# Gathering and scattering expert rows by index tables in a mixture-of-experts decoder layer

## The chip, the cores and the metric

The kernel runs on one core of one Trainium2 chip. The metric is device time in microseconds of one execution. Engines are named as in the profile: TensorE (PE, its weight loads PEld), VectorE (DVE), ScalarE (ACT), GpSimd (POOL) and SyncE (SP), which issues transfers.

## The reference, cut to what matters

One decoder layer on 1,024 tokens of width 1,024, all in float32: four kinds of attention side by side, then a mixture of 64 experts with two experts per token, then a norm. The change concerns the experts.

```
aff = sigmoid(hf @ router_w)                      # (1024, 64)
sel = aff + router_b
grp = argmax over 8 groups of (sum of the group's two best sel)
e_idx = top_k(where(in_grp, sel, -1e30), 2)       # two experts per token
gate = aff[e_idx] / sum(aff[e_idx])
# the rows of each expert, in token order:
out = (silu(xb @ w_gate[e]) * (xb @ w_up[e])) @ w_down[e]
y[tok] += out * gate
x = x + g_m * y ;  rms_norm(x, norm_final_g)
```

Each expert has w_gate and w_up of 1024 x 512 and w_down of 512 x 1024: 3 x 2 MB, 403 MB for all 64.

## The kernel before

The program is a sequence of blocks; in a block each engine runs its own list, the engines meet by semaphores, and a block ends when all engines are through. The order of work is written out by hand; there is no planner.

*Projection, then attention.* In `attend`, SP loads q, k of one head after the other into double buffers, POOL makes the bias and the values, and TensorE, ScalarE and VectorE work a pipeline over 128-query blocks. POOL also writes zeros: 32 transfers of 512 KB to `slots_out` and one to `slots_in`, seven ahead of a mixer's rounds (L1723, L1728).

*Routing block* (ends at L1122). SP issues weights ahead: gate, up, down of expert 0, gate of expert 1 (L940 to L943). VectorE normalises eight tiles to `xn` (L1011), TensorE turns them and multiplies by the router's weights, and VectorE picks the experts. `hot[p, j, t, e]` is 1 where token (t, p) has e as its j-th expert. Products with a triangle of ones give each row's rank within its expert (L988 to L990, read at L1075). VectorE adds the expert's first row to make `row_slot`, and POOL issues 16 indirect scatters of 128 rows each, so that `slots_in` holds all rows sorted by expert (L957). Meanwhile VectorE makes tables for experts of over 128 rows and `row_out`, where each token will find its results.

*Expert loop.* Two buffers of each kind, `b` 0 and 1. An expert of over 64 rows is done "full" (128 rows), others "half": 64 rows, whose two column halves use the upper and lower partitions. `by_size` reads the count and branches on each engine. TensorE's step n is: gate and up products of n, turn the activations of n-1, turn the rows of n+1, down product of n-1. SP loads gate and up weights of n+2 when the products of n are done, and down weights of n+1 when the down product of n-1 is done:

```
def step(n, b, gu_loads, dn_loads, xe_loads):
    first_products(n, b, gu_loads)
    turn_act(n - 1, 1 - b)
    if xe_loads is not None:
        take_rows(n + 1, 1 - b, xe_loads)
    last_product(n - 1, 1 - b, dn_loads)
```

POOL loads the rows of expert n as two direct transfers of 64 partitions from `slots_in` (`load_rows`, L1347), from the expert's first row on, always 64 or 128 rows long. ScalarE issues the stores of `oe` to `slots_out` likewise (L1377), two per expert; `oe` has one buffer. Rows beyond the expert's count are those of the next expert and are overwritten later, in order.

*Overflow block.* A loop over blocks beyond 128 rows; here its count is zero.

*Last block.* POOL gathers the two result rows of each token, 16 indirect transfers of 512 KB into a ring of three (L1545); VectorE multiplies by the gate and adds to `x1` (L1570, two per tile) and applies the final norm (L1562); SP stores.

Down weights: partition p holds, for each of four chunks k, row k*128+p of w_down, a run of 4 KB; gate and up weights have 16 KB in one run for each partition.

Of the kernel before, what the change touches and what calls it, by code (L numbers as in the profile page):

```python
# [65 lines left out]
IN_ROWS = 2 * T + EB  # L66
NOV_T = 16
NOV = (2 * T - 1) // (EB + 1)
OUT_ROWS = IN_ROWS + NOV * EB
# [36 lines left out]
def build(nc, x, c, ada_w, ada_b, norm_attn_g, norm_moe_g, norm_final_g, w_in, w_out,  # L106
# [10 lines left out]
    slots_in = dram("slots_in", [IN_ROWS, D])  # L117
    moe_rows = dram("moe_rows", [2, D])
    slots_out = dram("slots_out", [OUT_ROWS, D])

    with ctx:
# [8 lines left out]
        then = Chain(nc.gpsimd, sem("s_pool"))  # L130
        bank = ctx.enter_context(nc.psum_tensor("bank", [P, 8, 512], F32))
# [14 lines left out]
        row_slot = sb("row_slot", [P, NT, 2], I32)  # L146
        row_out = sb("row_out", [P, NT, 2], I32)
        starts = sb("starts", [1, NE], I32)
# [24 lines left out]
        zeros = squares  # L173
# [28 lines left out]
        s_zfill = sem("s_zfill")  # L202
# [364 lines left out]
        with nc.Block() as block:  # L567
# [179 lines left out]
        zeros = at_("zeros", [P, D])  # L747
# [4 lines left out]
            first_map=first_map, spare=spare, pool_spare=pool_spare, nil=nil, zeros=zeros, slots_in=slots_in, slots_out=slots_out, s_zfill=s_zfill, y=y, v_tok=v_tok, kc_t=kc_t, vc=vc, nsa_gate=nsa_gate, neg_lam=neg_lam,  # L752
# [123 lines left out]
        wu = [e_("wu0", [P, DC, DF])]  # L876
        wd = [e_("wd0", [P, FC, D])]
        gate_v = exp_w_gate[0].rearrange("e (p k) f -> e p k f", k=DC)
        up_v = exp_w_up[0].rearrange("e (p k) f -> e p k f", k=DC)
        down_v = exp_w_down[0].rearrange("e (k p) d -> e p k d", p=P)  # L880
# [4 lines left out]
        h2_t = r_("h2_t", [P, DC, T])  # L885
        rw = r_("rw", [P, DC, NE])
        rb = r_("rb", [P, NE])
        aff = r_("aff", [P, NT, NE])
# [7 lines left out]
        hot = r_("hot", [P, 2, NT, NE])  # L896
        both = r_("both", [P, NT, NE])
        tiles_before = r_("tiles_before", [P, NT + 1, NE])
        before = r_("before", [P, NT, NE])
        tmp = r_("tmp", [P, NT, NE])  # L900
        iota_e = r_("iota_e", [P, NE])
        iota_g = r_("iota_g", [P, NE])
        steps = r_("steps", [P, 8])
        counts = r_("counts", [P, NE])
        cmp8 = r_("cmp8", [P, NE, 8])
        first = r_("first", [P, NE])
        ov_row = r_("ov_row", [P, NE])
        ovn = r_("ovn", [P, NE])
        ov_end = r_("ov_end", [P, NE])
        ov_base = r_("ov_base", [P, NE])  # L910
        ones_row = r_("ones_row", [P, NE])
        iota_b = r_("iota_b", [1, NOV_T])
        ended = r_("ended", [1, NOV_T, NE])

        begun = h2_t[0:1, 0, :].rearrange("p (b e) -> p b e", e=NE)
        over_f = r_("over_f", [1, 2 * NOV_T + 1])
        rank = r_("rank", [P, NT, 8])
        slot_f = r_("slot_f", [P, NT, 2])
# [12 lines left out]
        s_starts = sem("s_starts")  # L931
        s_scat = sem("s_scat")
        with nc.Block() as block:
            @block.sync
            def _(sp):
                sp.dma_start(rw[:, :, :], router_w.rearrange("(p k) e -> p k e", k=DC)).then_inc(s_ld4, 16)
                sp.dma_start(rb[:, :], router_b.rearrange("(a e) -> a e", a=1).to_broadcast([P, NE])).then_inc(s_ld4, 16)

                sp.dma_start(g_fin[:, :], norm_final_g.rearrange("(a d) -> a d", a=1).to_broadcast([P, D])).then_inc(s_g6, 16)
                sp.dma_start(wg[0][:, :, :], gate_v[0]).then_inc(s_gu[0], 16)  # L940
                sp.dma_start(wu[0][:, :, :], up_v[0]).then_inc(s_gu[0], 16)
                sp.dma_start(wd[0][:, :, :], down_v[0]).then_inc(s_dn[0], 16)
                sp.dma_start(wg[1][:, :, :], gate_v[1]).then_inc(s_gu[1], 16)  # L943

            @block.gpsimd
            def _(pool):
# [5 lines left out]
                pool.memset(ones_row[:, :], 1.0).then_inc(s_iota, 1)  # L952

                pool.wait_ge(s_slot, 1)
# [5 lines left out]
                pool.wait_ge(s_scat, 16 * 2 * NT)  # L960

            @block.tensor
            def _(pe):
                n = 0
                for g in range(2):
# [13 lines left out]
                    for i in range(4):  # L979
                        t = 4 * g + i  # L980
                        for k in range(DC):
                            mm = pe.matmul(bank[:, 2, t * NE:(t + 1) * NE], h2_t[:, k, t * P:(t + 1) * P], rw[:, k, :],
# [9 lines left out]

            @block.scalar
            def _(act):
                for n in range(0, 16, 2):
                    k, g = n % 8, n // 8
                    act.wait_ge(s_tr4, n + 1)
                    act.activation(h2_t[:, k, g * 512:g * 512 + 512], bank[:, 0, :], ACT.Identity, bias=moe_perm[:, 0, k:k + 1],
# [5 lines left out]
            def _(dve):  # L1004
# [11 lines left out]
                for m in range(1, 16, 2):  # L1016
                    k, g = m % 8, m // 8
                    dve.wait_ge(s_tr4, m + 1)
                    dve.tensor_scalar(h2_t[:, k, g * 512:g * 512 + 512], bank[:, 1, :], moe_perm[:, 1, k:k + 1],
# [20 lines left out]
                dve.wait_ge(s_iota, 5)  # L1040
# [13 lines left out]
                for j in range(2):  # L1054
                    link(dve.tensor_tensor(hot[:, j, :, :], wide(iota_e[:, :], [P, NT, NE], "p (a e) -> p a e", a=1),
                                           gidx_f[:, :, j:j + 1].to_broadcast([P, NT, NE]), ALU.is_equal))
                link(dve.memset(tiles_before[:, 0, :], 0.0))
# [5 lines left out]
                def pick(o, table, j):  # L1063

                    link(dve.tensor_tensor(tmp[:, :, :], hot[:, j, :, :], table, ALU.mult))
                    link(dve.reduce_sum(o, tmp[:, :, :], AX_X))

                for j in range(2):
                    pick(rank[:, :, j], aff[:, :, :], j)
                link(dve.tensor_tensor(rank[:, :, 2], rank[:, :, 0], rank[:, :, 1], ALU.add))  # L1070
                link(dve.reciprocal(rank[:, :, 2], rank[:, :, 2]))
                for j in range(2):
                    link(dve.tensor_tensor(row_gate[:, :, j], rank[:, :, j], rank[:, :, 2], ALU.mult))
                dve.wait_ge(s_pre, 1)
                link(dve.tensor_copy(before[:, :, :].rearrange("p t e -> p (t e)"), bank[:, 3, :]))  # L1075
                link(dve.tensor_copy(counts[:, :], bank[:, 4, 0:NE]))

                link(dve.tensor_tensor_scan(first[:, :], ones_row[:, :], counts[:, :], 0.0, ALU.mult, ALU.add))
                link(dve.tensor_tensor(first[:, :], first[:, :], counts[:, :], ALU.subtract))
                dve.tensor_copy(starts[:, :], first[0:1, :]).then_inc(s_starts, 1)  # L1080
                dve.tensor_copy(sizes[:, :], counts[0:1, :]).then_inc(s_starts, 1)
                wide_e = lambda ap: wide(ap, [P, NT, NE], "p (a e) -> p a e", a=1)

                def slots(o, table):
                    for j in range(2):
                        pick(o[:, :, j], table, j)

                link(dve.tensor_tensor(keep[:, :, :], before[:, :, :], wide_e(first[:, :]), ALU.add))
                slots(slot_f, keep[:, :, :])
                link(dve.tensor_copy(row_slot[:, :, :], slot_f[:, :, :]))  # L1090
                dve.sem_inc(s_slot, 1)

                link(dve.tensor_tensor(cmp8[:, :, :], wide(counts[:, :], [P, NE, 8], "p (e a) -> p e a", a=1),
                                       wide(steps[:, :], [P, NE, 8], "p (a s) -> p a s", a=1), ALU.is_gt))
# [873 lines left out]
```

## Time and profile before

| what | value |
|---|---|
| median of 3 runs | 2342.02 us (2334.33 to 2364.62) |
| the profiled execution | 2348.56 us, its span 2346.9 us |
| mean granted TensorE clock | 0.886 |
| busy: TensorE, VectorE, ScalarE, POOL | 1893.2, 851.4, 385.3, 225.6 us |
| HBM read, written | 518.96, 63.77 MB |

Times within the profile start with the first instruction. An engine's busy time is that of its instructions; the DMA share is the mean busy share of the core's 16 DMA engines. A row of a timeline names the start, the length, the engine, the line of the code, what is written and what is read, and in brackets how long the engine was idle before and what ended that. Queue q1 is SP's, q10 ScalarE's, q0 POOL's.

### The profile page before, as it was taken

Reading aid. Unit: us, or ns where it says so; the run is one execution under the profiler, and the core shown is the slowest. Engines: PE = TensorE matmul, PEld = TensorE weight load, DVE = VectorE, ACT = ScalarE, POOL = GpSimd, SP = SyncE. Lnnn points to the kernel's source line nnn. Section 1 sums busy time; section 2 is a strip of 40 time slices with the busy share of each in tenths; the row PEclk is TensorE's granted clock in tenths of the full one; section 3 lists DMA queues with packets and bytes.
Section 4 is the critical chain, followed back from the end, with each engine's and each line's share of the span. In section 5 each row is a group of like instructions: output and inputs, shape, how many; then the busy total and the mean of one; then the engine's idle time right before and its main releaser. Section 6 shows DMA issues by size and latency. Waiting matters only on the chain. (4 is left out here: it accounts for less than half of the span.)

```text
span 2346.9 us, 37111 instructions
## 1 busy us (share of the span) xinstructions
PE 1893.2 (81%) x12207; PEld 1187.0 (51%) x12208; DVE 851.4 (36%) x2089; ACT 385.3 (16%) x961; POOL 225.6 (10%) x339
## 2 busy tenths in 40 slices
PE   4999999489999997986187777887888877988871
PEld 4455579367667785435044444444544544544530
DVE  2211210367535576124623223333233222333335
ACT  1100000067635574101000000000000000000002
POOL 0200000123101220000300000000000000000003
PEclk9999999589669698995589898999899988999995
DMA  6844200234723665003479999999999999999986
GB/s 223 306 159 157 81 36 1 47 85 138 196 57 108 153 146 172 0 12 146 184 281 396 393 398 384 392 400 393 399 399 395 407 398 391 397 377 383 392 353 220
DMA packets 137329, 583.98 MB, mean 249 GB/s; under 512 B 18652, under 2 KB 47444, under 8 KB 120852
## 3 DMA queue, kind: packets, MB, share of 16 engines
q1 hardware_dynamic: 103864, 483.61, 56.4%
q0 software_dynamic: 23136, 80.03, 10.0%
q10 hardware_dynamic: 10240, 19.14, 2.2%
q8 instruction: 56, 0.92, 0.2%
q14 instruction: 33, 0.27, 0.0%
HBM read 518.96 MB, written 63.77 MB: 248 GB/s over the span
## 5 line engine op out<-in xcount | busy, mean ns | idle before, releaser
L1178 PE MATMUL bank<-wg,xe_t 128*64 128x256 f32 x1760 | 255.3, 454 | 136.9 <-DMA wu<-in_exp_w_up 135.3
L1178 PEld LDWEIGHTS bank<-wg,xe_t 128*64 128x64 f32 x1760 | 166.8, 165 | 245.3 <-issue 208.6
L1197 PE MATMUL bank<-wd,act_t 128*64 128x512 f32 x880 | 203.5, 603 | 60.8 <-ACT act_t L1230 60.8
L1208 DVE TENSOR_TENSOR xe_mid<-bank,gain_half 128x512 f32<-128x512 f32 x55 | 38.0, 692 | 562.8 <-PE bank L1162 562.8
L352 PE MATMUL bank<-x,win 128*128 128x512 f32 x480 | 209.2, 593 | 1.9 <-ACT x L389 1.9
L1214 ACT ACTIVATE act_h<-bank 128x256 f32<-128x256 f32 (+1 forms) x64 | 26.5, 414 | 1063.0 <-PE bank L1178 781.1
L1178 PE MATMUL bank<-wu,xe_t 128*64 128x256 f32 x1760 | 200.3, 379 | 0.0
L1178 PEld LDWEIGHTS bank<-wu,xe_t 128*64 128x64 f32 x1760 | 142.6, 137 | 47.3
L1347 POOL DMA_DIRECT2D xe<-slots_in x128 | 67.0, 524 | 1009.2 <-PE bank L1162 995.5
L1834 ACT ACTIVATE probs<-probs,low 128x128 f32<-128x128 f32 (+3 forms) x224 | 148.6, 664 | 40.8 <-DVE low L1892 38.5
L1197 PEld LDWEIGHTS bank<-wd,act_t 128*64 128x64 f32 x880 | 70.1, 138 | 158.8 <-issue 158.8
L352 PEld LDWEIGHTS bank<-x,win 128*128 128x128 f32 x480 | 90.7, 191 | 109.1 <-issue 106.4
L1794 PE MATMUL bank<-ident,probs 128*128 128x128 f32 x788 | 142.2, 301 | 3.5 <-ACT probs_t L1848 3.5
L1814 PE MATMUL bank<-vb,probs_t 128*64 128x64 f32 x3024 | 139.5, 238 | 0.0
L1814 PEld LDWEIGHTS bank<-vb,probs_t 128*64 128x64 f32 x3024 | 111.5, 146 | 37.8 <-issue 36.6
L1777 PE MATMUL bank<-ka,qb 128*128 128x512 f32 (+3 forms) x272 | 115.0, 443 | 19.3 <-DMA neg_slope<-in_neg_slopes 11.0
L1222 DVE RECIPROCAL act_h<-act_h 128x256 f32<-128x256 f32 (+1 forms) x64 | 126.6, 1978 | 2.2
L1848 ACT COPY probs_t<-bank 128x128 f32<-128x128 f32 (+3 forms) x224 | 100.0, 446 | 145.0 <-PE bank L1794 143.9
L793 PE MATMUL bank<-wo,y_t 128*128 128x512 f32 x256 | 110.3, 593 | 1.7 <-DVE y_t L858 0.9
L1794 PEld LDWEIGHTS bank<-ident,probs 128*128 128x128 f32 x788 | 101.4, 156 | 19.9 <-issue 7.0
L369 PE MATMUL bank<-win,x 128*128 128x256 f32 (+4 forms) x640 | 98.7, 317 | 0.0
L1892 DVE CUSTOM_DVE_ANT_0 probs<-bank,bias 128x640 f32<-128x640 f32 (+8 forms) x160 | 98.3, 614 | 0.0
(298 smaller groups left out, 2045.1 us busy)
## 6 DMA issues: line engine op xcount, KB each, us to landing
wg<-in_exp_w_gate SPq DMA_DIRECT2D x64, 2048.0 KB, 18.7
wu<-in_exp_w_up SPq DMA_DIRECT2D x64, 2048.0 KB, 24.7
wd<-in_exp_w_down SPq DMA_DIRECT2D x64, 2048.0 KB, 25.3
ada<-in_ada_w SPq DMA_DIRECT2D x24, 1024.0 KB, 5.9
slots_out<-zeros POOLq DMA_DIRECT2D x32, 512.0 KB, 6.7
qk_rows<-xt POOLq DMA_DIRECT2D x28, 512.0 KB, 3.6
xe<-slots_in POOLq DMA_DIRECT2D x110, 128.0 KB, 6.8
slots_out<-oe ACTq DMA_DIRECT2D x110, 128.0 KB, 7.5
```

What stands on the lines that cost most here:

```text
L352: mm = pe.matmul(bank[:, 4 + i % 2, :], win[:, k, c0:c0 + P], ht[:, k, half * 512:half * 512 + 512], start=(k == 0), stop=(k == DC - 1))
L369: mm = pe.matmul(bank[:, 6 + b, at:at + w], ht[:, k, t * P:(t + 1) * P], win[:, k, c0:c0 + w], start=(k == 0), stop=(k == DC - 1))
L793: mm = pe.matmul(bank[:, 2 + 2 * (t % 2) + half, :], y_t[:, k, t * P:(t + 1) * P], wo[:, k, half * 512:half * 512 + 512], start=(k == 2), ...
L1178: mm = pe.matmul(gate_up[buf][h * HB:(h + 1) * HB, i, 0:DF // 2], rows_of_chunk(k, full), w[:, k, h * DF // 2:(h + 1) * DF // 2], **ends)
L1197: mm = pe.matmul(bank[half * HB:(half + 1) * HB, DOWN, :], flat[:, at:at + HB], w, **ends)
L1222: dve.reciprocal(h, h).then_inc(sems[1], 1)
L1777: mm = pe.matmul(o, qb[b][:, queries], ka[b][:, keys], start=True, stop=m.is_diff)
L1794: mm = pe.transpose(bank[:, 4 + j // 4, j % 4 * P:(j % 4 + 1) * P], probs[:, k % 4, j * P:(j + 1) * P], ident[:, :])
L1814: mm = pe.matmul(bank[q, 6 + i % 2, 0:HD], probs_t[:, i % 2, j, q], vb[b][:, first + j, :], start=(j == 0), stop=(j == nb - 1))
L1834: act.activation(p, p, ACT.Exp, bias=low[:, i:i + 1], scale=-1.0, accum_out=total[:, i:i + 1]).then_inc(s_exp, 1)
L1848: act.copy(probs_t[0:kw, i % 2, 0:min(nb, 4), :].rearrange("p a b -> p (a b)"), bank[0:kw, 4, 0:w]).then_inc(s_cp0, 1)
L1892: dve.tensor_tensor_reduce(out=probs[:, k % 4, 0:w], in0=s, in1=add, scale=-1.0, scalar=neg_sink[:, b:b + 1] if m.is_swa else HUGE, op0=AL ...
```

## The change

`slots_in` and `slots_out` go. `xn` is stored as it is, in token order, to `xn_rows` (eight transfers of 512 KB by POOL as each tile is normalised). Results go to `expert_out`, whose row 2*token+j belongs to the token's j-th expert. In place of sorted rows there are index tables: products of a one-hot of the rank (`slot_hot`) with a one-hot of the expert times a code (`hot_codes`) give for each slot and expert the token (to read) and the result row (to write). A slot without a token gets an index out of bounds. For half experts a second table has half rows: the two halves of a row go to the two halves of the partitions. POOL issues, per expert, one indirect gather and one indirect scatter; ScalarE issues no store. `oe` has two buffers. The zero fills go. The tables for overflow are made in the overflow block, if its count is over zero; the gates and the overflow's experts in the loop, after VectorE's products of expert 0. Up weights of expert 1 are loaded in the routing block.

Down weights: partition q holds rows 2q and 2q+1 of each half, runs of 8 KB; the activations are turned by every second column to fit.

```diff
-        down_v = exp_w_down[0].rearrange("e (k p) d -> e p k d", p=P)
+        down_v = exp_w_down[0].rearrange("e (h q c) d -> e q h (c d)", h=2, c=2)
+        by_pairs = lambda w: w[:, :, :].rearrange("p (h c) d -> p h (c d)", h=2)
...
+                sp.dma_start(wu[1][:, :, :], up_v[1]).then_inc(s_gu[1], 16)
...
-                for t in range(NT):
-                    for j in range(2):
-                        pool.indirect_dma_start(
-                            out=slots_in, out_offset=bass.IndirectOffsetOnAxis(ap=row_slot[:, t, j:j + 1].bitcast(U32), axis=0),
-                            in_=xn[:, t, :], in_offset=None).then_inc(s_scat, 16)
+                for t in range(NT):
+                    pool.wait_ge(s_xn4, t + 1)
+                    pool.dma_start(xn_rows[t * P:(t + 1) * P, :], xn[:, t, :]).then_inc(s_xst, 16)
+                for j in range(2):
+                    pool.wait_ge(s_hot, j + 1)
+                    for c in range(2):
+                        pool.tensor_tensor(hot_codes[:, j * NT:(j + 1) * NT, c, :], hot[:, j, :, :],
+                                           codes[:, j, :, c].rearrange("p (t a) -> p t a", a=1).to_broadcast([P, NT, NE]),
+                                           ALU.mult).then_inc(s_codes, 1)
...
+                for n in range(2 * NT):
+                    mm = pe.matmul(bank[:, 5, 0:2 * NE], slot_hot[:, n, :], hot_codes[:, n, :, :].rearrange("p c e -> p (c e)"),
+                                   start=(n == 0), stop=(n == 2 * NT - 1))
+                pe.matmul(bank[:, 6, 0:2 * NE], twice[:, :, :].rearrange("p h r -> p (h r)"), slot_codes[:, :], start=True, stop=True).then_inc(s_table, 1)
...
+                    for t in range(NT):
+                        last = dve.tensor_scalar(slot_hot[:, j * NT + t, :], iota_r[:, :], rank_f[:, j, t:t + 1], None, ALU.is_equal)
...
-                mm = pe.transpose(bank[:, ACT_T, m * P:(m + 1) * P], act_h[buf][:, m * P:(m + 1) * P], ident[:, :])
+                columns = act_h[buf][:, m // 2 * 2 * P:(m // 2 + 1) * 2 * P].rearrange("p (q c) -> p c q", c=2)[:, m % 2, :]
+                mm = pe.transpose(bank[:, ACT_T, m * P:(m + 1) * P], columns, ident[:, :])
...
+        def table_rows(table, full):
+            return table if full else table.rearrange("t (h n) -> (t h) n", h=2)
+        def gather_rows(pool, index, buf, full, done):
+            rows = table_rows(xn_rows, full)
+            pool.indirect_dma_start(
+                out=xe[buf][:, 0:rows.shape[1]], out_offset=None, in_=rows,
+                in_offset=bass.IndirectOffsetOnAxis(ap=index[:, :].bitcast(U32), axis=0),
+                bounds_check=rows.shape[0] - 1, oob_is_err=False).then_inc(done, 16)
...
+                for i in range(2):
+                    pool.memset(xe[i][:, :], 0.0).then_inc(s_clean, 1)
...
+                def scatter(n, b):
+                    def stage(full):
+                        pool.wait_ge(s_oe_v, n + 2)
+                        idle(pool, 2)
+                        table = idx_full if full else idx_half
+                        pool.tensor_copy(ix_out[b][:, :], table[:, 1, ds(n, 1)]).then_inc(s_ix_out, 1)
+                        pool.wait_ge(s_ix_out, n + 1)
+                        idle(pool, 3)
+                        scatter_rows(pool, ix_out[b], b, full, s_out5[b])
+                    by_size(pool, n, stage)
+                for n in range(3):
+                    gather(n, n % 2)
+                with pool.Fori(0, NE // 2 - 2) as it:
+                    gather(it * 2 + 3, 1)
+                    scatter(it * 2, 0)
+                    gather(it * 2 + 4, 0)
+                    scatter(it * 2 + 1, 1)
...
-                        act.wait_ge(s_out5, n * 32 + 32)
-                        act.wait_ge(s_oe_v, n + 2)
-                        for rows, tile in halves(slots_out, start, full, oe):
-                            act.dma_start(rows, tile).then_inc(s_out5, 16)
...
                 products(0, 0)
+                gates()
...
+                pairs = expert_out.rearrange("(t p j) d -> t p (j d)", p=P, j=2)
+                for t in range(NT):
+                    sp.dma_start(rows_ab[:, t, :, :].rearrange("p j d -> p (j d)"), pairs[t]).then_inc(s_xr[t], 16)
...
-                    for row in range(filled, min(filled + 7 * P, OUT_ROWS), P):
-                        pool.dma_start(slots_out[row:row + P, :], zeros[:, :]).then_inc(s_zfill, 16)
```

`idle` is an operation of one column on POOL. A gather of n waits until the rows of n-2 are turned, as a load did before; rows whose index is out of bounds are to keep what they had.

## Rows read from the trace of the kernel before

**Rows 1.** The page's 40 slices: DMA busy, tenths
```profile
DMA  6844200234723665003479999999999999999986
```

**Rows 2.** Stages: us, busy us (instructions) of each engine, clock, DMA share, GB/s
```profile
1190.00:2280.00 1090.00, 876.16 (x5192) 497.44 (x5192) 346.08 (x441) 51.05 (x126) 63.80 (x122) 0.93 1.01 393
1160.00:1190.00 30.00, 19.30 (x44) 9.15 (x44) 3.69 (x7) 0.49 (x1) 3.21 (x6) 0.69 0.32 106
1050.00:1160.00 110.00, 43.43 (x198) 36.76 (x198) 61.32 (x204) 9.47 (x13) 18.40 (x21) 0.57 0.41 160
```

**Rows 3.** DMA queues, 1190 to 2280 us: packets, MB, share
```profile
q1 hardware_dynamic: 51092, 392.11, 91.1%
q0 software_dynamic: 6368, 18.10, 5.8%
q10 hardware_dynamic: 9920, 18.62, 4.4%
```

**Rows 4.** Timeline of TensorE in the loop: start us, us, line, operation
```profile
1234.21 0.44 PE L1184 MATMUL bank<-ident,act_h 128*128 128x128 f32 x2
...
1240.37 3.67 PE L1178 MATMUL bank<-wg,xe_t 128*64 128x256 f32 x32 [0.41 <-DMA wu<-in_exp_w_up]
...
1247.42 0.44 PE L1184 MATMUL bank<-ident,act_h 128*128 128x128 f32 x2
...
1490.24 7.03 PE L1175 MATMUL bank<-wu,xe_t 128*128 128x512 f32 x16
...
1512.03 7.10 PE L1195 MATMUL bank<-wd,act_t 128*128 128x512 f32 x16 [1.05 <-ACT act_t L1230]
```

**Rows 5.** DMA queues, 1056 to 1066 us, then 2270 to 2279
```profile
q1 hardware_dynamic: 317, 4.04, 100.0%
...
q1 hardware_dynamic: 856, 3.44, 94.8%
```

**Rows 6.** Groups of instructions by form, POOL: busy us, mean ns, idle
```profile
L1739 POOL TENSOR_TENSOR vb<-v_tok,nil 128x512 f32<-128x512 f32 x24 | 24.9, 1037 | 0.0
...
L957 POOL DMA_INDIRECT slots_in<-xn,row_slot x16 | 16.9, 1054 | 85.0 <-DVEq L1091 80.5 <-issue 4.6
L1545 POOL DMA_INDIRECT row_a<-slots_out,row_out x8 | 11.6, 1451 | 78.0 <-PEq L1530 70.8 <-DVE x L1570 6.6 <-issue 0.6
...
L1720 POOL MEMSET zeros<- 128x1024 f32 x1 | 1.0, 962 | 0.1
```

**Rows 7.** DMA issues, whole run: count, KB, us to landing
```profile
ada<-in_ada_w SPq DMA_DIRECT2D x24, 1024.0 KB, 5.9
...
xe<-slots_in POOLq DMA_DIRECT2D x18, 256.0 KB, 8.1
```

**Rows 8.** Timeline of SP and TensorE at the loop's start
```profile
1189.65 0.35 SPq L1266 DMA_DIRECT2D wg<-in_exp_w_gate  x1
...
1207.66 3.67 PE L1178 MATMUL bank<-wg,xe_t 128*64 128x256 f32 x32
```

**Rows 9.** Timeline of the routing stage: TensorE, VectorE, POOL
```profile
1123.85 2.08 PE L988 MATMUL bank<-tiles_before,ones 128*128 128x512 f32 x2 [22.37 <-DVEq L1061]
...
1127.79 0.69 DVE L1075 COPY before<-bank 128x512 f32<-128x512 f32 x1 [0.18 <-PE bank L990]
...
1133.69 1.47 POOL L957 DMA_INDIRECT slots_in<-xn,row_slot  x1 [80.47 <-DVEq L1091]
...
1154.16 0.96 POOL L957 DMA_INDIRECT slots_in<-xn,row_slot  x1 [0.30 <-issue]
...
1167.99 1.97 PE L1162 MATMUL bank<-ident,xe 128*128 128x128 f32 x8 [40.30 <-DMA xe<-slots_in]
```

**Rows 10.** Waits, 565 to 900 us: total, times, longest
```profile
PE bank L1777 <- DMA sink<-in_swa_sinks: 5.9, 2, 3.4
```

**Rows 11.** Timeline of VectorE in the last stage
```profile
2309.03 1.28 DVE L1570 SCALAR_TENSOR_TENSOR x<-row_a,row_gate,x 128x1024 f32<-128x1024 f32 x1 [12.67 <-DMA row_b<-slots_out,row_out]
...
2330.44 1.28 DVE L1570 SCALAR_TENSOR_TENSOR x<-row_a,row_gate,x 128x1024 f32<-128x1024 f32 x1 [1.24 <-DMA row_b<-slots_out,row_out]
```

More of the change, by code:

```diff
@@ L895, in build @@
         keep = r_("keep", [P, NT, NE])
-        hot = r_("hot", [P, 2, NT, NE])
         both = r_("both", [P, NT, NE])
         tiles_before = r_("tiles_before", [P, NT + 1, NE])
-        before = r_("before", [P, NT, NE])
-        tmp = r_("tmp", [P, NT, NE])
         iota_e = r_("iota_e", [P, NE])
         iota_g = r_("iota_g", [P, NE])
[L903 to L918, printed above, removed]
+        twice = r_("twice", [P, 2, HB])
+        half_no = r_("half_no", [P, 1])
+        slot_codes = r_("slot_codes", [P, 2 * NE])
+        pad_full = r_("pad_full", [P, 2 * NE])
+        pad_half = r_("pad_half", [P, 2 * NE])
+        coded_half = r_("coded_half", [P, 2 * NE])
         s_ld4 = sem("s_ld4")
@@ L1080, in _ @@
[L1080 to L1094, printed above, removed]
-                link(dve.reduce_sum(ovn[:, :], cmp8[:, :, :], AX_X))
-                link(dve.tensor_tensor_scan(ov_end[:, :], ones_row[:, :], ovn[:, :], 0.0, ALU.mult, ALU.add))
@@ L1131, in build @@
         act_t = e_("act_t", [P, FC, EB])
-        oe = e_("oe", [EB, D])
+        oe = [e_(f"oe{i}", [EB, D]) for i in range(2)]
+        ix_in = [e_(f"ix_in{i}", [EB, 1], I32) for i in range(2)]
+        pool_idle = e_("pool_idle", [EB, 8])
+        ix_out = [e_(f"ix_out{i}", [EB, 1], I32) for i in range(2)]
+        picked = e_("picked", [P, NT, 3])
+        cmp8 = e_("cmp8", [P, NE, 8])
+        ovn = e_("ovn", [P, NE])
+        ov_end = e_("ov_end", [P, NE])
+        ended = e_("ended", [1, NOV_T, NE])
+        over_f = e_("over_f", [1, NOV_T + 1])
         gain_half = e_("gain_half", [P, DC])
@@ L1151, in build @@
         s_oe_v = sem("s_oe_v")
[L1152 removed]
+        s_out5 = [sem(f"s_out5{i}") for i in range(2)]
+        s_clean = sem("s_clean")
+        s_ix_in = sem("s_ix_in")
+        s_ix_out = sem("s_ix_out")
         gate_up = [bank[:, 2 * i:2 * i + 2, :] for i in range(2)]
@@ new lines, in _ @@
+                    there(dve.reduce_sum(block_no, ov_steps[:, :, :], AX_X))
+                    there(dve.scalar_tensor_tensor(out=inside, in0=block_no, scalar=-float(EB), in1=both_ranks, op0=ALU.mult, op1=ALU.add))
+                    for j in range(2):
+                        there(dve.tensor_tensor(tmp[:, :, :], hot[:, j, :, :], wide(ov_base[:, :], [P, NT, NE], "p (a e) -> p a e", a=1), ALU.mult))
+                        there(dve.reduce_sum(ov_no[:, 2, j, :], tmp[:, :, :], AX_X))
+                    there(dve.tensor_tensor(base_no, base_no, block_no, ALU.add))
```

359 lines of the change are left out of this document (211 added, 148 removed).

## The prediction, made before the change was run

> **What bounds the kernel now.** I read the stages first [rows 1, 2]. Through the expert loop the DMA engines are busy at 101% of 1,090 us and move 393 GB/s, and in the 40 slices the same 9s stand from slice 22 to 38; TensorE is busy for 876 us of that, at a granted clock of 0.93. In the 110 us of routing ahead of it, the DMA share is 0.41, in the 30 us between routing and the loop's steady state 0.32. So there are two kinds of time: a long stretch that costs what its bytes cost, and seams in which DMA waits for a chain of instructions.
>
> The queues of the loop come next [rows 3]. Weights (q1) take 91.1% of 1,090 us for 392.11 MB: 993 us, 2.53 us/MB. Rows read (q0) take 5.8% for 18.10 MB, 63.2 us, 3.49 us/MB; rows written (q10) 4.4% for 18.62 MB, 48.0 us, 2.58 us/MB. The shares add to 101.3%: nearly nothing overlaps, so a microsecond of row traffic taken away should come off the end. TensorE has room. A half step (expert of at most 64 rows; two products of 3.65 us, the transposes, a down product of about the same) with hardly a wait goes from 1234.21 to 1247.42, less 0.41 of waiting 12.8 us [rows 4]; 63 of these are 806 us. A full expert adds 2 x (7.03 - 3.65) = 6.8 us of products and 7.1 - 3.65 = 3.45 us of down product, and eight more of them come after the first one (18 row loads of 256 KB, two each [rows 7]): 82 us. That makes 890 us, against 1,090 of DMA.
>
> **Loop: row traffic.** Removed: 63.2 + 48.0 = 111.2 us of DMA time [rows 3]. It is so much because 64 experts move 128 x 2 KB or 128 x 4 KB each way whether a slot is used or not. Added: by index only slots that hold a token move, 2,048 rows of 4 KB (2 x 1,024 assignments), 8.39 MB each way, some 16.5 MB after the first gathers. Both directions now use q0; at its 3.49 us/MB that is 57.6 us. Bounds: 42.6 us at q10's 2.58, and, if half rows of 2 KB cost as much as whole ones, 99 (nine full experts hold at least 585 of the 2,048 rows, the other 1,463 would move in twice the packets). I take q0's own price, since it is the queue and the kind of address. Gain (111.2 - 57.6)/1.013 = **53 us** (12 to 68).
>
> **Loop: w_down in 8 KB runs.** Half as many packets for 132 MB. Where down weights pass nearly alone (4 KB runs), q1 moves 3.44 MB in 94.8% of 9 us, 403 GB/s; where gate and up weights pass alone (16 KB), 4.04 MB in 10.0 us, 404 [rows 5]. In the clear the run length shows no gain: 0. In the loop q1 makes 395; if the whole shortfall from 404 were the 4 KB runs, 993 - 392.1/0.404 = 22 us would go. I take **10 us**, the loop being the stretch in question but sharing being an equally good cause of its shortfall. The Trainium skill (DMA: Bandwidth & Descriptors, "Why small descriptors are slow (HBM only)") has a fixed overhead of about 3 cycles per packet beside one cycle per 32 bytes; by it 4 KB to 8 KB would give 131 x 2 against 259 cycles, 1.1% of the down third, an estimated 4 us. The rows in the clear are nearer to that than to 22.
>
> The transposes now read every second column of act_h: two (or four) calls a step, 0.44 us today [rows 4]. Nothing in the trace reads TensorE operands at a stride; between 0 and a doubling, 64 x 0.44 = 28 us of TensorE, which lies in the 200 us that it waits for DMA. Cost 0, and 28 us if DMA were no longer the bound.
>
> **Loop: the new POOL order.** Per expert POOL now does one gather, one scatter, two index copies, up to four idles. An indirect issue takes 1.05 us, or 1.45 where VectorE runs wide operations beside it [rows 6]; a small operation about 0.2. With some 2 us of size loads and branches: 2 x (1.5 + 4 x 0.2 + 1) = 6.6 us of a step of 16. POOL waits for outputs(n) before scatter n, and gather n+4 is queued behind that; it is issued at the end of step n+1 and needed in step n+3 after the products, one step and 7 us later, about 23 us. Row loads of a full expert land 8.1 us after issue today [rows 7]. Hidden. Stores leave ACT's queue, so its copies no longer stand behind waits for oe. VectorE gets gates() after products(0): 17 operations that stood in the routing stage, 0.14 to 1.21 us each, 9 us with their gaps. Expert 0's products end at 1189.65 and TensorE wants the rows of expert 2 at 1207.66 [rows 8], 18 us later; VectorE's work till then is some 7 us of products(0), 9 of gates() and 1.4 of take_rows(2). It fits by half a microsecond, and beyond it TensorE waits for DMA anyway. 0.
>
> **Seam ahead of the loop.** Now: the ranks are read at 1127.79, 16 scatters are issued from 1133.69 to 1155.1, drain, and expert 0's rows are there at 1168.0 [rows 9]. After: the ranks' two halves are 0.69 + 0.69 us plus eight comparisons of 128 columns, about 0.15 each (512 columns take 0.43), 2.7 us each, from 1127.8 to 1133.2. TensorE follows with 16 products of 128 columns; at the clock of this stage 512 columns took 2.08 us in both passes, so 0.52 each, 8.3 us from 1130.4 to 1138.8. Then one copy, one more product, four small operations: about 1141. POOL's hot_codes (4 x 1.04 us [rows 6] from 1120) are done by then, and so are the eight stores of xn, which follow the norms. The stage ends some 20 us earlier. In the loop's first instructions POOL adds two fills of 0.96 us, an index copy, idles, and an indirect in place of a direct issue: +3 us. First rows: 1151, **17 us earlier** (12 to 22). The weight stream restarts when expert 0's products end (SP at 1189.65 [rows 8]), so it moves by the same. w_up of expert 1, loaded earlier now, ran in an idle gap already: 0.
>
> **Attention.** 32 fills of 512 KB leave POOL's queue, 0.54 us each, and 16.8 MB leave the DMA engines. TensorE waited there 5.9 us for loads that were under way beside fills [rows 10], and what else waited for POOL's late bias may double it: 0 to 12, **5 us**.
>
> **End.** Gathers (first sum at 2309.03, then three waits of VectorE of up to 1.24 us, together 3) become eight plain 1 MB loads issued at once [rows 11]. The 1 MB loads of ada_w landed in 5.9 us [rows 7], so the first sum starts about 2307.5; 1.5 + 3 = **4.5 us**. VectorE's 3.9 us a tile is then late next, the loads coming every 2.6 us. Between loop and end, ACT's copy moves up 2 us, and the last scatter lands 2 us later than a direct store: 0.
>
> **Sum.** 53 + 10 + 17 + 5 + 4.5 = 89.5 us. The profiled execution took 2348.56 (span 2346.9), so 2259; the median of the runs shown is 6.5 lower: **2252 us**, 3.8% faster.
>
> **Rivals.** *Unused slots still move.* If an index out of bounds costs its bytes, 36.7 MB at 3.49 us/MB is 128 us in place of 57.6: 70 us less gain, 2322. For it: no index of the trace is out of bounds, so none shows what one costs. Against: xe is filled with zeros first, which has a point only where rows are left unwritten. *Rows ride in gaps.* If the weights alone set the rate, the 53 us go and 2305 stays. Against: the shares add to 101.3%; for: 395 GB/s of weights under sharing against 403 alone. *Slower: each of the 64 x 2 x 128 = 16,384 index slots costs a 4 KB packet's time,* in the expert loop, on the DMA engines: 3.49 us/MB x 4.1 KB = 14.3 ns, 234 us instead of 57.6, 177 us more: 2429. It decides for slower by over 2% once row traffic passes 57.6 + 89 + 47 = 194 us. Against: today's q0 price already holds pieces of 2 KB, in every half expert [rows 3]. A rule of the Trainium skill against this change (same page, "SWDGE vs HWDGE vs iDMA"): GpSimd writes these descriptors into SBUF and VectorE's two-port mode locks it out. The rows of 1.05 against 1.45 us agree [rows 6]; by it POOL pays up to 1 us more for each of 128 transfers, which decides only if a step's POOL work passes 16 us, so it belongs with the slower cases.
>
> **How the numbers follow.** Forecast 0.70, unused slots 0.15, gaps 0.10, slower 0.05. 2% (47 us) is about what a measurement tells from no change. Low end: all bounds on the good side, 68 + 22 + 22 + 12 + 6 = 130 from 2342, 2212. High end: 2310, which takes in the gaps and leaves out 0.20. The forecast's own range is 2212 to 2293 (row traffic at its dear end, 41 us). Faster by over 2% (below 2295): 0.70 and half of the gaps, 0.75; within 2%: 0.20; slower 0.05.
>
> **What would show it.** q0 about 16.5 MB and no q10 in the loop; loop about 1,027 us with DMA still at 100%; first rows of expert 0 landing some 17 us sooner after the counts; TensorE's waits in the loop still ended by weights. It is wrong if q0 carries 33 MB or more, if its time per MB is far over 3.5 us, if transposes of xe wait for DMA, or if the DMA share falls below 0.97 in the loop.

## The result and the profile after

The kernel after takes 2207.09 us, median of 4 runs (2200.07 to 2214.91), against 2339.72 us for the kernel before in the same series: a ratio of 0.9414 (of the mean times; the two medians alone give 0.9433), 95% interval 0.9338 to 0.949. That is 5.9% less, where 3.8% had been forecast, and just below the low end of the range, 2212. The profiled execution took 2210.61 us, its span 2208.8 us. One run of all that follow counts as slow, being over 1.5% above the fastest of its kernel: the longest of after_wd_split (2927.69 us; its other three took 2847 to 2888), which its ratio leaves out, but not its median and its profile.

The 138 us between the two spans, stage by stage, from the first and last instructions of each stage in the two traces:

| stage | before | after | difference | forecast |
|---|---|---|---|---|
| start to the router's first load (SP) | 1051.7 | 1042.1 | -9.5 | -5 |
| from there to the transposes of expert 0's rows | 116.3 | 98.6 | -17.8 | -17 |
| these transposes to ScalarE's first exponential | 21.5 | 20.3 | -1.2 | 0 |
| first to last exponential ("the stream") | 1089.9 | 988.7 | -101.2 | -63 |
| last exponential to ScalarE's small copy that opens the overflow block | 21.3 | 17.6 | -3.7 | 0 |
| from there to the end (the last block) | 46.2 | 41.5 | -4.7 | -4.5 |

The rows of the page and of the stages that answer to [rows 1, 2]; first the 40 slices of DMA, then three windows with busy time, clock, DMA share and GB/s.

```profile
DMA  6855210223533145301509999999999999999995
```
```profile
1162.00:2150.00 988.00, 854.27 (x5192) 496.47 (x5192) 353.25 (x457) 50.74 (x125) 191.19 (x490) 0.96 0.99 413
1135.00:1162.00 27.00, 18.11 (x44) 8.72 (x44) 3.21 (x4) 0.60 (x1) 4.96 (x13) 0.75 0.07 21
1042.00:1135.00 93.00, 49.78 (x232) 42.56 (x232) 50.06 (x190) 8.10 (x10) 18.28 (x28) 0.60 0.42 167
```

Over the loop DMA is still nearly always busy (0.99), at 413 GB/s in place of 393 (not everywhere: see the run with all slots); the 27 us ahead of it are still a seam, with a DMA share of 0.07, as up weights of expert 1 are loaded by then. The queues of that stretch answer to [rows 3]: packets, MB, share of 16 engines.

```profile
q1 hardware_dynamic: 34949, 391.88, 94.8%
q0 software_dynamic: 10927, 16.21, 4.4%
```

Two prices matter here. Rows cost 4.4% of 988 us for 16.21 MB, 2.68 us/MB, where 3.49 had been taken over. And the weights, whose bytes did not change, cost 94.8% of 988 us for 391.88 MB, 2.39 us/MB instead of 2.53. On 392 MB that is some 55 us, of which the forecast held 10. This is what the experiments had to explain.

TensorE's half step [rows 4], the groups of POOL [rows 6], the start of the weight stream [rows 8], the routing stage [rows 9] and the last block [rows 11] read after the change:

```profile
1186.77 0.50 PE L1185 MATMUL bank<-ident,act_h 128*128 128x128 f32 x2
...
1199.04 0.51 PE L1185 MATMUL bank<-ident,act_h 128*128 128x128 f32 x2
```
```profile
L1248 POOL DMA_INDIRECT xe<-xn_rows,ix_in x64 | 68.1, 1064 | 35.4 <-issue 35.4
L1255 POOL DMA_INDIRECT expert_out<-oe,ix_out x64 | 66.9, 1046 | 34.8 <-issue 34.8
```
```profile
1116.33 2.08 PE L1003 MATMUL bank<-tiles_before,ones 128*128 128x512 f32 x2 [25.25 <-DVEq L1087]
1123.72 5.98 PE L1012 MATMUL bank<-h_t 128*128 128x128 f32 x32 [3.29 <-DVE h_t L1095]
...
1136.14 1.15 POOL L1248 DMA_INDIRECT xe<-xn_rows,ix_in  x1 [0.62 <-issue]
...
1140.67 1.97 PE L1162 MATMUL bank<-ident,xe 128*128 128x128 f32 x8 [10.04 <-DMA xe<-xn_rows,ix_in]
...
1161.15 0.35 SPq L1276 DMA_DIRECT2D wg<-in_exp_w_gate  x1
```
```profile
2172.95 2.61 DVE L1666 SCALAR_TENSOR_TENSOR x<-rows_ab,row_gate,x 128x1024 f32<-128x1024 f32 x2 [11.84 <-DMA rows_ab<-expert_out]
2176.66 2.60 DVE L1666 SCALAR_TENSOR_TENSOR x<-rows_ab,row_gate,x 128x1024 f32<-128x1024 f32 x2 [1.10 <-DMA rows_ab<-expert_out]
```

The turns at a stride of two take 0.50 us for 0.44, a half step without a wait for a load 12.3 us, and from 1200 to 2140 us TensorE waits nowhere for rows, 90.2 us for weights.

### The profile page after: what moved, and what is told of

It is laid out like the page before. It is cut to its first block and busy times, and to the rows that moved or that the text cites. A ratio compares the mean times of both kernels' runs of the same rounds, so it can differ in the third digit from the quotient of the medians.

```text
span 2208.8 us, 37012 instructions
## 1 busy us (share of the span) xinstructions
PE 1874.1 (85%) x12241; PEld 1191.7 (54%) x12242; DVE 846.6 (38%) x2088; ACT 384.5 (17%) x961; POOL 319.8 (14%) x678
## 5 line engine op out<-in xcount | busy, mean ns | idle before, releaser
L1178 PE MATMUL bank<-wg,xe_t 128*64 128x256 f32 x1760 | 234.7, 426 | 87.7 <-DMA wu<-in_exp_w_up 85.0
L1178 PEld LDWEIGHTS bank<-wg,xe_t 128*64 128x64 f32 x1760 | 158.3, 154 | 183.9 <-issue 139.3
L1241 POOL TENSOR_TENSOR pool_idle<-ones 128x1 f32<-128x1 f32 x254 | 48.3, 190 | 758.8 <-DVE oe L1237 626.0
```

The costliest lines, as they stand in the source:

```text
L1178: mm = pe.matmul(gate_up[buf][h * HB:(h + 1) * HB, i, 0:DF // 2], rows_of_chunk(k, full), w[:, k, h * DF // 2:(h + 1) * DF // 2], **ends)
```

## The experiments

The first four tested two theories. **R**: the longer runs of w_down made the weights cheaper. **S**: less row traffic beside the weights made them cheaper. Six of the later eight tested a third, which the first four had left (the other two, zero fills and runs of 16 KB in place, test smaller terms). **P**: the kernel before loads an expert's rows as two transfers of 64 partitions, and a transfer that writes half of the partitions is slow and slows the weights that are under way with it. Its rivals were **Q**, ScalarE's second hardware queue beside SP's, and **L**, direct loads on GpSimd's queue as such. Some profiles, with what each made of the stream; us/MB is the queue's share times the stream over its MB.

| kernel | median, us | ratio to before (95%) | stream, us | weights, us/MB | rows on q0, us/MB |
|---|---|---|---|---|---|
| before | 2339.7 | 1 | 1089.9 | 2.53 | 3.49 |
| before_runs8 | 2344.43 | 1.0014 (0.9984 to 1.0045) | 1084.3 | 2.52 | 3.23 |
| before_rows128 | 2274.29 | 0.973 (0.9684 to 0.9776) | 1023.6 | 2.41 | 2.55 |
| before_loads128 | 2277.81 | 0.9719 (0.9676 to 0.9762) | 1024.2 | 2.40 | 2.55 |
| before_thin_loads | 2260.79 | 0.9658 (0.9594 to 0.9722) | 1004.3 | 2.44 | (4 MB left) |
| before_thin_stores | 2310.67 | 0.9886 (0.9853 to 0.9919) | 1052.3 | 2.53 | 3.49 |
| after | 2207.09 | 0.9414 (0.9338 to 0.949) | 988.7 | 2.39 | 2.68 |
| after_runs4 | 2215.02 | 0.9441 (0.9402 to 0.9479) | 1000.1 | 2.42 | 2.71 |
| after_runs16 | 2196.31 | 0.9391 (0.9352 to 0.9431) | 985.0 | 2.37 | 2.68 |
| after_w16 | 2203.45 | 0.9409 (0.937 to 0.9449) | 987.1 | 2.37 | 2.68 |
| after_all_slots | 2231.8 | 0.9542 (0.9514 to 0.957) | 1014.2 | 2.38 | 2.46 (36.7 MB) |
| after_wd_split | 2882.13 | 1.2262 (1.2172 to 1.2352) | 1733.7 | 4.12 | 4.81 |
| after_wd_evens | 2206.28 | 0.9434 (0.9401 to 0.9467) | 992.2 | 2.39 | 2.69 |
| after_fills | 2216.13 | 0.9463 (0.9428 to 0.9499) | 990.3 | 2.39 | 2.69 |

In the kernels without the zero fills the router's first load comes between 1016.9 and 1046.9 us, with the same instructions ahead of it (TensorE busy for 916 to 944 us, at a granted clock of 0.93 to 0.90). So the stream tells more of a small effect in the loop than the whole time does, but each stream is that of one profile. after_fills runs the same loop as the kernel after, and its stream is 1.6 us longer: differences of that size say nothing.

**Run length in the kernel before.**
```diff
-        down_v = exp_w_down[0].rearrange("e (k p) d -> e p k d", p=P)
+        down_v = exp_w_down[0].rearrange("e (h q c) d -> e q h (c d)", h=2, c=2)
...
-                mm = pe.transpose(bank[:, ACT_T, m * P:(m + 1) * P], act_h[buf][:, m * P:(m + 1) * P], ident[:, :])
+                columns = act_h[buf][:, m // 2 * 2 * P:(m // 2 + 1) * 2 * P].rearrange("p (q c) -> p c q", c=2)[:, m % 2, :]
+                mm = pe.transpose(bank[:, ACT_T, m * P:(m + 1) * P], columns, ident[:, :])
```


> The kernel before with one part of the change alone: w_down in runs of 8 KB and the transposes of every second column; rows as before. Theory R (run length: 4 KB runs cost the busy loop some 40 us over what 8 KB runs cost): 2340 - 40 = about 2300 us, weights (q1) near 2.43 us/MB in the loop against 2.53. Theory S (sharing: weights got cheaper because there is less row traffic between them): 2330 us or more, weights still at 2.51 us/MB or over.

The whole time stayed the same and the stream fell by 5.6 us.

**Run length in the kernel after**, the opposite edit (runs of 4 KB and plain turns).

> The changed kernel with w_down in 4 KB runs and the transposes of neighbouring columns again. Theory R: 2207 + 40 = about 2247 us, weights near 2.49 us/MB. Theory S: 2207 to 2217, weights still at 2.39 to 2.42.

The stream grew by 11.4 us; the ratios 0.9441 and 0.9414 can't be told apart. Six to eleven microseconds fit the 10 of the forecast, so theory R falls as the cause of the excess.

**Runs of 16 KB**, by taking rows in another order for the down product (which then pairs other rows of w_down).
```diff
-    sp.dma_start(by_pairs(wd[b]), down_v[ds(n, 1)].rearrange("a p h n -> p (a h) n"))
+    sp.dma_start(by_pairs(wd[b]).rearrange("p k d -> p (k d)"), down_v[ds(n, 1)].rearrange("a p h n -> p (a h n)"))
```


> The changed kernel with w_down read in one run of 16 KB per partition. The down product then pairs activations with other rows of w_down, so the output is another one; instructions, bytes and waits are unchanged. Theory R, with a fixed cost per packet: halving the packets once more gives half of what 4 to 8 KB gave at the most, 5 to 20 us, 2187 to 2202. Theory S: 2207, no change.

The stream is 3.7 us shorter. The rest of its lower span is an earlier start of the stream, by 26 us, at a higher clock in attention (0.93 ahead of the router's first load, for 0.90), which this edit doesn't touch.

**All slots move.** Each unused slot gets an index that is in bounds: it reads some row and writes a spare row of its own.
```diff
-  link(dve.tensor_scalar(pad_full[:, :], slot_codes[:, :], 0.5, 4.0 * T, ALU.is_lt, ALU.mult))
+  link(dve.scalar_tensor_tensor(out=pad_full[:, :], in0=slot_codes[:, :], scalar=0.5, in1=unused[:, :], op0=ALU.is_lt, op1=ALU.mult))
```


> The changed kernel with every unused slot given a valid index: gathers read some row for it, scatters write it to a row of its own beyond those that are read. Row traffic of the loop is then that of the kernel before, 37 MB in place of 16. Theory R (rows and weights add up, the price of weights does not depend on rows): 21 MB more at 2.68 us/MB, 55 us, about 2262, weights at 2.39 us/MB. Theory S: the weights lose their gain too, another 40 us, about 2300, weights near 2.5.

Queues of its stream:
```profile
q1 hardware_dynamic: 34856, 391.20, 91.7%
q0 software_dynamic: 10901, 36.66, 8.9%
```
With as much row traffic as before (36.66 MB; before 18.10 and 18.62) the stream is only 25.5 us longer, and the weights stay at 2.38 us/MB. Theory S falls too. So the 20.45 MB of rows that the change saves are worth 25.5 us, 1.25 us per MB, half of any price that the queues show (q0 itself took 90.3 us in place of 43.5). The traces put the other half down to time in which DMA waits. GB/s in 40 slices of the stream, of the kernel after and then with all slots, show where:
```profile
GB/s 395 422 423 422 422 424 425 421 425 423 421 384 426 404 422 426 421 425 422 417 381 378 424 423 425 421 425 423 424 422 370 425 423 389 382 344 411 423 421 407
...
GB/s 396 421 426 422 425 427 421 428 423 426 426 421 430 421 427 424 426 423 424 426 423 430 421 428 424 425 424 423 427 421 430 424 424 419 412 361 427 424 426 420
```
With fewer rows the kernel after falls behind in places, and these places are full experts. Two stretches of it, one of half experts and one of full ones (columns as in [rows 2]):
```profile
1500.00:1600.00 100.00, 82.07 (x544) 48.30 (x544) 35.28 (x49) 5.50 (x14) 20.67 (x53) 0.96 1.01 424
2000.00:2040.00 40.00, 38.88 (x112) 17.92 (x111) 14.41 (x12) 2.15 (x4) 6.23 (x16) 1.00 0.89 355
```
There TensorE is busy for 38.88 of 40 us, and DMA waits for it. As an estimate, 408.12 MB at the 422 GB/s of the stream with all slots would take 967 us, 22 less than measured; with the 25.5 that is about the 46.8 us which q0 saved.

**Where the kernel before loses.** What is left is the way in which rows move, and 5 us windows of the loop of before show it. Between 1238 and 1243 us a row load is under way, issued at 1235.94; between 1258 and 1263 us only stores are. GB/s and the queues, in that order:

```profile
DMA packets 411, 1.62 MB, mean 324 GB/s; under 512 B 48, under 2 KB 48, under 8 KB 400
...
q1 hardware_dynamic: 315, 1.36, 80.7%
q0 software_dynamic: 96, 0.26, 19.3%
...
DMA packets 604, 2.13 MB, mean 427 GB/s; under 512 B 43, under 2 KB 43, under 8 KB 596
...
q1 hardware_dynamic: 444, 1.87, 92.0%
q10 hardware_dynamic: 160, 0.26, 13.8%
```

The engines are full in both, but beside the load everything moves at 324 GB/s. Five microseconds at 324 instead of 427 lose 1.2 us, and there are 62 such loads: an estimate of 75 us from one load. This could have been read before the change was run.

**One transfer over 128 partitions.** Half experts then put the two halves of a row into neighbouring partitions, so they compute on another arrangement, and the kernel's results are not those of the layer.
```diff
-            for h in range(2):
-                part = tile[h * HB:(h + 1) * HB, :]
-                if full:
-                    yield table[ds(row + h * HB, HB), :], part
-                else:
-                    yield table[ds(row, HB), h * 512:h * 512 + 512], part[:, 0:512]
+            if full:
+                yield table[ds(row, EB), :], tile[:, :]
+            else:
+                yield table[ds(row, HB), :].rearrange("t (h n) -> (t h) n", h=2), tile[:, 0:512]
```


> The kernel before, with the rows of an expert loaded as one transfer over all 128 partitions and stored as one, instead of two transfers over 64 partitions each; bytes, pieces of 2 or 4 KB, queues and places in the buffers stay (for experts of up to 64 slots the two halves of a row lie in neighbouring partitions instead of 64 apart, so those experts compute on another arrangement). Theory P, the transfers over 64 partitions are what makes the row packets and the weights beside them dear: in the loop of the kernel before, weights cost 2.53 us per MB and rows on the software queue 3.49, after the change 2.39 and 2.68; 392 MB and 18 MB at the lower prices are 55 and 15 us less, so about 2275 us, a ratio of 0.965 to 0.98. Theory Q, a second hardware queue beside the weights' one is what does it: no change, 0.995 to 1.005, as the stores stay on it. Theory L, direct loads by GpSimd's software queue are dear whatever their partitions: no change either.

The median, 2274.29, is the one that theory P gave. Queues of its stream, and then its window from 1238 to 1243 us, with a load issued at 1236.14:
```profile
q1 hardware_dynamic: 50845, 391.12, 91.9%
q10 hardware_dynamic: 8928, 18.62, 4.7%
q0 software_dynamic: 5392, 18.09, 4.5%
...
DMA packets 426, 1.93 MB, mean 387 GB/s; under 512 B 32, under 2 KB 32, under 8 KB 400
...
q1 hardware_dynamic: 346, 1.67, 82.3%
q0 software_dynamic: 80, 0.26, 13.7%
```
The same bytes on the same queues: 66 us less in the stream, and both prices fall to those of the kernel after.

**Loads alone over 128 partitions**, the stores as before.

> The kernel before with the loads of an expert's rows alone as one transfer over 128 partitions; the stores stay two of 64 (experts of up to 64 slots then compute on another arrangement of their rows). With both as one transfer the stream fell from 1089.9 to 1023.6 us, the weights from 2.53 to 2.41 us per MB. If only transfers that write SBUF are hurt by covering half of the partitions (with loads cut the weights fell to 2.44, with stores cut they stayed at 2.53): the same here, a stream of 1020 to 1030 us, a ratio of 0.970 to 0.978. If stores take part by their share: about half of it, 1055 us, 0.985.

The same again (stream 1024.2), so the stores have no part in it. They cost 4.7% of the stream, 2.58 us/MB, from 64 partitions or from 128.

**Thin stores and thin loads.** The first leaves most of the experts' results unstored, the second most of their input unread.
```diff
-  act.dma_start(rows, tile).then_inc(s_out5, 16)
+  act.dma_start(rows[:, 0:128], tile[:, 0:128]).then_inc(s_out5, 16)
```
```diff
-  pool.dma_start(tile, rows).then_inc(s_xe[b], 16)
+  pool.dma_start(tile[:, 0:128], rows[:, 0:128]).then_inc(s_xe[b], 16)
```


> The kernel before, with each store of an expert's rows cut to its first 128 columns (most of the experts' results are left out, the buffer keeps what it held). Their queue moves 18.6 MB in 48 us of the loop at 2.58 us per MB; about 4.5 MB stay, so their own bytes are worth some 35 us. Theory Q (the second hardware queue makes the weights dear): the weights' price falls too, 35 plus about 55 us, 2250 us or a ratio near 0.96. Theories P and L (the loads do it): the weights' price stays at 2.5 us per MB, 35 us at most, a ratio of 0.985.

> The kernel before, with each load of an expert's rows cut to its first 128 columns, and zeros put into the rest once ahead of the loop (most of the experts' input is left out). About 4 of 18 MB stay, at 3.49 us per MB the bytes left out are worth 47 us. Theories P and L: the weights get cheaper too, to about 2.42 us per MB (another 40 us), so 2255 us or 0.962. Theory Q: 47 us alone, 2295 us or 0.98, with the weights at 2.5 us per MB.

The weights' queue (and for thin stores ScalarE's) in the streams of thin stores and of thin loads:
```profile
q1 hardware_dynamic: 50968, 391.62, 94.0%
q10 hardware_dynamic: 9903, 4.07, 1.4%
```
```profile
q1 hardware_dynamic: 50885, 391.28, 95.1%
```
Without most of the stores the weights stay at 2.53 us/MB, so Q falls. The stream is 37.6 us shorter for 14.55 MB, 2.58 us/MB: where DMA sets the time throughout, row bytes are worth their queue's whole price. Without most of the loads they fall to 2.44, and the stream by 86 us. L alone falls by the kernels over 128 partitions, whose loads are direct too.

**w_down in two halves**, in the kernel after.
```diff
-  sp.dma_start(by_pairs(wd[b]), down_v[ds(n, 1)].rearrange("a p h n -> p (a h) n")).then_inc(s_dn[b], 16)
+  for q in range(2):
+      sp.dma_start(by_pairs(wd[b])[q * 64:q * 64 + 64], down_v[ds(n, 1), q * 64:q * 64 + 64].rearrange("a p h n -> p (a h) n")).then_inc(s_dn[b], 16)
```


> The kernel after, with w_down of an expert loaded in two transfers of 64 partitions each, one behind the other, with the same bytes in the same runs of 8 KB, a third of all weights. Theory P: transfers over half of the partitions are slow whoever issues them, so the price of w_down rises from 2.39 us per MB of the weights by a third or more where they are alone (131 MB by 0.8 us per MB is 100 us, a ratio to the kernel before near 0.985); if only the mixture with other transfers counts, something between, 0.95 to 0.98. Theory L: only GpSimd's queue is concerned, the time stays at 0.94.

**w_down in even and odd partitions**, the same with `[q::2]`.

> The kernel after, with w_down loaded in two transfers of 64 partitions again, but the even partitions in one and the odd ones in the other, in the same runs of 8 KB. With partitions 0 to 63 and 64 to 127 it took 2882 us, weights at 4.1 us per MB. Theory P, that what counts is which partitions a transfer writes at a time (a contiguous half leaves half of the write paths idle, every second partition uses all of them): back to nearly the time of the kernel after, 2.4 to 2.5 us per MB, a ratio of 0.94 to 0.97. Rival N, that the number of partitions or of transfers counts: it stays near 1.22. By a rule of the Trainium skill (SBUF — State Buffer, Door 1: The DMA port swizzle) partitions 0 to 63 reach 8 of 16 ports and a set that has members on both sides of 64 and in every group of four reaches all; it would give the first outcome.

The loop from 1200 to 2100 us of the split by halves, then of the split by parity: busy times, clock, DMA share, GB/s.
```profile
1200.00:2100.00 900.00, 452.30 (x2505) 248.15 (x2506) 160.29 (x209) 24.00 (x60) 90.26 (x232) 0.74 1.01 220
```
```profile
1200.00:2100.00 900.00, 779.67 (x4676) 453.55 (x4674) 311.46 (x396) 46.49 (x114) 175.38 (x449) 0.96 0.99 412
```
Both are 64 partitions at a time, two transfers, the same runs. By halves the engines are as full and move 220 GB/s; by parity 412. The loss by halves went far past what was expected (a stream 745 us longer, where the estimate for w_down was 100), since gate and up weights beside it slowed as well: of fifty 2 us windows from 1300 to 1400 us, only two move more than 300 GB/s. The order in DRAM is not the cause: a half reads two stretches of 512 KB without a gap, the even partitions every second 8 KB. By halves is what the kernel before did with rows. For weights this settles theory P over rival N: it is not how many partitions a transfer covers, but which. For rows, P rests on the kernels over 128 partitions and on this likeness; rows by even and odd partitions were not run.

A rule of the Trainium skill bears on it (SBUF — State Buffer, "Door 1: The DMA port swizzle"): what counts is how many of 16 ports the partitions of a transfer reach, and partitions 0 to 63 reach only 8, as 64 to 127 do; by its table of ports the even partitions reach all 16, and so do the odd ones. It gives 196 GB/s against 328 for 1 MiB over 64 and 128 partitions. The two kernels above agree with it, with 220 and 412 GB/s of mixed traffic. By this rule of the Trainium skill stores from 64 partitions would be as slow; here they were not (2.58 us/MB either way, 427 GB/s beside them), and the measurement decides. Why stores are spared is open.

**The zero fills back in attention**, into a table that nothing reads.
```diff
+  if not m.is_diff:
+      for row in range(filled, min(filled + 7 * P, 32 * P), P):
+          pool.dma_start(filled_rows[row:row + P, :], zeros[:, :]).then_inc(s_bias, 16)
```


> The kernel after, with the 33 fills of 512 KB put back on GpSimd's queue in attention (into a table that nothing reads). From the start to the router's first load, the time beyond TensorE's busy time was 108 to 116 us in five profiles of kernels with the fills and 98 to 101 in five without. If the fills are what costs it: 108 to 116 here, 8 to 16 us more than the kernel after, a ratio of 0.945 to 0.950. If it is another part of the change in these stages (the ranks in GpSimd's and VectorE's instructions, another layout): 98 to 101, 0.941.

From the start to the router's first load: before, after, and with the fills.
```profile
0.00:1051.66 1051.66, 943.99 (x6739) 640.36 (x6740) 405.05 (x1401) 311.89 (x797) 120.66 (x174) 0.90 0.40 115
```
```profile
0.00:1042.11 1042.11, 944.01 (x6739) 641.07 (x6740) 404.83 (x1401) 311.18 (x797) 102.35 (x140) 0.90 0.35 100
```
```profile
0.00:1050.07 1050.07, 944.05 (x6739) 640.89 (x6740) 404.37 (x1401) 311.73 (x797) 120.67 (x174) 0.90 0.39 115
```
By chance the three have the same TensorE time, so they compare well: the fills cost 8.0 us of the 9.5, and the time beyond TensorE's is 106 us, 2 under the expected stretch. That the median rose by 9 us fits.

**Runs of 16 KB with every row in its place.**
```diff
-  w[:, k, h * DF // 2:(h + 1) * DF // 2]
+  w[:, k, :].rearrange("p (q h c) -> p h q c", h=2, c=2)[:, h]
```


> The kernel after, with w_down in one run of 16 KB per partition: partition p holds rows 4p to 4p+3, full experts turn every fourth column, and for experts of up to 64 slots the gate and up products read their weights in pairs of columns, so that each half of the partitions holds two of each four columns. Runs of 4, 8 and 16 KB gave streams of 1000, 989 and 985 us with the same rows. If TensorE's reading in pairs costs nothing on the path: 4 us less than the kernel after, 0.937 to 0.941. If the products take longer (64 of them between the landing of the weights and the exponential, say a tenth more of 7 us): 0.7 us in each of 63 steps, 45 us, 0.955 to 0.965.

The stream is 987.1 us, the products of up weights that read pairs of columns take 388 ns on the mean, against 379, and the ratio can't be told from that of the kernel after. The second outcome falls; a gain of 2 us in the stream is too small to count on.

## Why the prediction was wrong

The sign and the seam were right; the loop's gain was too small by 38 us.

- **The step that failed** is the first of the loop, on row traffic. It took the prices of [rows 3] to belong to each queue: 3.49 us/MB to q0 ("the queue and the kind of address"), and the 993 us of the weights to the weights, but for their run length. In fact the loads, by covering half of the partitions, were dear themselves and raised the weights' price from 2.40 to 2.53. This was worth 65.7 us (1089.9 to 1024.2), and the forecast had nothing for it. Gathers and scatters over all partitions came to 2.68 us/MB on the same q0. The shares that add to 101.3% showed that no engine was idle; they did not show that a busy engine was moving at its rate.
- **The bytes of unused slots** were the same step's whole gain, 53 us. By the run with all slots they are worth 25.5, less than half. The rival "rows ride in gaps" had the weights alone set the rate, and the thin stores, worth their full price, speak against that. What held the gain back, by the estimate of 22 us from the traces, is a second miss: 890 us of TensorE against 1,090 of DMA are sums over the loop, and at full experts TensorE comes first once rows are few. The two misses have opposite signs, so the 53 stands nearer to the 91.2 measured (65.7 + 25.5) than its reasons deserve.
- **Run length**: 10 forecast, 11.4 in the stream by the kernel after with 4 KB runs, 5.6 in the kernel before. The rows in the clear [rows 5], near 0, were a poorer guide than the middle. The rule of the Trainium skill on the overhead of a packet (DMA: Bandwidth & Descriptors, "Why small descriptors are slow (HBM only)") had given an estimate of 4 us, under both measurements. The three terms add to 65.7 + 25.5 + 11.4 = 102.6 us against 101.2 measured. From loads over 128 partitions to all slots moving, with as many bytes, the stream falls by 10.0 us (1024.2 to 1014.2): run length accounts for it, and row addresses by index and stores on q0 show no price of their own.
- **Turned activations, POOL's order, VectorE's gates**: hidden for half experts, as forecast: TensorE's long wait in the loop is still for weights (the page has 85.0 us of it behind wu). In the stretches of full experts, where TensorE sets the pace, the slower turns can count; no run shows by how much.
- **Seam**: 17 forecast, 17.8 measured, in part by luck, as two differences in its parts nearly cancel: the products for the ranks came 2.0 us later after the router's first load than before (74.2 for 72.2), and from them to the first rows it took 24.3 us, where 27.2 were forecast, 2.3 of the difference because the 16 products of the tables took 5.98 us and not 8.3.
- **Attention**: 5 forecast, 9.5 measured, 8.0 of it by the fills. **End**: 4.5 forecast, 4.7 measured. Between loop and end 0 forecast, 3.7 measured: 2.6 of it because the last down product ran in 3.65 us instead of 6.23.
- **Rivals**: unused slots don't move (16.21 MB on q0), and had they, it would have cost 25 us and not 70. A slot out of bounds doesn't cost a 4 KB packet's time: q0's whole share is 43.5 us. In the loop indirect issues took 1.05 and 1.06 us on the mean. The rule of the Trainium skill (same page, "SWDGE vs HWDGE vs iDMA") that VectorE in its two-port mode can lock out GpSimd's writing of descriptors leaves no mark in these means.
- **What would show it**: the marks on q0's bytes, on the first rows (19.8 us sooner after the products of the counts, 44.1 to 24.3) and on TensorE's waits came as written; the loop came out at 989 us instead of 1,027.

## What to carry to other kernels

A DMA share of 100% says that the engines are occupied, not that they move what they can (0.99 at 412 GB/s, 1.01 at 220): compare the GB/s of short windows with and without a given kind of transfer in flight before taking a price from a queue's share. Look at which partitions each transfer writes; here 18 MB of loads over half of the partitions cost 66 us beside 392 MB of weights, and one transfer over all 128 gave back half of the gain of a whole rewrite with a few lines (in that form half experts compute on another arrangement, which a usable kernel would have to put right). Take the worth of bytes from what goes away with them, not from their queue's price alone, and look stretch by stretch at which engine sets the time once they are gone.

## What was not expected of the hardware

- Two transfers over partitions 0 to 63 and 64 to 127 made 8 KB runs of weights, and everything beside them, move at 220 GB/s; the same by even and odd partitions at 412.
- Stores from 64 partitions cost nothing more than from 128.
- Rows added to the kernel after cost 1.25 us/MB at the end, while their queue shows 2.46, as part of them filled time in which DMA had waited; stores taken from a full stream were worth 2.58.
- Turning every second column took 0.50 us for two, where plain columns took 0.44.
